# Differential attention with its minima and exponentials two row blocks ahead, and a tanh in place of a sigmoid in the first layer

### What is the reference?

```python
y = jax.nn.gelu(y.reshape(bsz, L, SSM_WIDTH))
y = y * jax.nn.sigmoid(y @ w_glu + b_glu)
```

```python
s = jnp.einsum("bqhcd,bkhcd->bhcqk", qi, k) * scale + bias[None, :, None]
s = jnp.where(rel >= 0, s, -jnp.inf)
p = jax.nn.softmax(s, axis=-1)
w = p[:, :, 0] - lam * p[:, :, 1]
o = jnp.einsum("bhqk,bkhv->bqhv", w, v)
...
o = rmsnorm(o, subln_w) * (1.0 - lam_init)
y_b = o.reshape(b, L, DA_WIDTH) * jax.nn.silu(g)
```

### What was edited?

In `diff_attend` the offset between the step and the block grows by one for three of the engines (`AHEAD = 2`): PE computes in step k the logits of block k+3, DVE the minima of block k+2, ACT the exponentials of block k+2. The logits of the next head's block 0 so stand in step 5, those of block 2 in step 7. `E` has three buffers; `combine` writes its result over the first half of `E`, `W` is gone, `combine` no longer waits for PE's transposes, and `exps` waits for the transposes of three blocks earlier. The mean and the reciprocal on DVE and the square root on ACT are replaced by a logarithm and an exponential on ACT, from a set of functions that holds both and that is loaded once, ahead of the first head. The scaling of `sw` moves from the start of DVE's stream to step 3 of the first head. POOL's and SP's streams keep their order, but for one memset.

In `attend_and_scan` the eight moves on DVE and the eight sigmoids on ACT become eight tanh on ACT, each straight from PSUM and right behind its product, with half the bias; the output of gelu's input is halved, and the product on DVE becomes (tanh + 1)·y.

```diff
@@ attend_and_scan
-                def move_mix(i):
-                    dve.wait_ge(mixed, i + 1)
-                    if i == 0:
-                        dve.wait_ge(bias_ld, DMA)
-                    dve.tensor_scalar(mix[:, i, :], acc[:, :, :].rearrange("p a b -> p (a b)"), bias[:, i // 2:i // 2 + 1], None,
-                                      ALU.add).then_inc(mix_moved, 1)
...
-                    dve.tensor_tensor(yv, yv, mix[:, i, :], ALU.mult).then_inc(gated, 1)
+                    dve.scalar_tensor_tensor(yv, mix[:, i, :], 1.0, yv, ALU.add, ALU.mult).then_inc(gated, 1)
...
+                    if n == HALVE_AT:
+                        dve.wait_ge(bias_ld, DMA)
+                        dve.tensor_scalar(bias, bias, 0.5, None, ALU.mult).then_inc(halved, 1)
...
-                                       ACT.Copy).then_inc(y_moved, 1)
+                                       ACT.Copy, scale=0.5).then_inc(y_moved, 1)
+                    elif MIX <= g:
+                        i = g - MIX
+                        act.wait_ge(mixed, i + 1)
+                        if i == 0:
+                            act.wait_ge(halved, 1)
+                        act.activation(mix[:, i, :], acc[:, :, :].rearrange("p a b -> p (a b)"), ACT.Tanh,
+                                       bias=bias[:, i // 2:i // 2 + 1]).then_inc(mix_moved, 1)
...
-                    if n == SIGMOID_AT:
-                        for i in range(8):
-                            act.wait_ge(mix_moved, i + 1)
-                            act.activation(mix[:, i, :], mix[:, i, :], ACT.Sigmoid).then_inc(gate, 1)
@@ diff_attend
+    AHEAD = 2
+    WEIGHT_STEP = 3
...
-        E = pl.sb("E", [P, 2, 2, L])
-        W = pl.sb("W", [P, 2, L])
+        E = pl.sb("E", [P, 3, 2, L])
...
-                        mm = pe.transpose(pE[:, c, :], W[:, qb % 2, c * P:(c + 1) * P], ident[:, :])
+                        mm = pe.transpose(pE[:, c, :], E[:, m % 3, 0, c * P:(c + 1) * P], ident[:, :])
...
-                        if k + 2 < TT:
-                            logits(h, s, k + 2)
+                        if k + AHEAD + 1 < TT:
+                            logits(h, s, k + AHEAD + 1)
                         elif not last:
-                            logits(h + 1, 1 - s, k + 2 - TT)
+                            logits(h + 1, 1 - s, k + AHEAD + 1 - TT)
...
-                    dve.wait_ge(turned, m + 1)
-                    dve.scalar_tensor_tensor(W[:, qb % 2, 0:w], E[:, qb % 2, 1, 0:w], v[:, 1, 3:4], E[:, qb % 2, 0, 0:w],
+                    dve.scalar_tensor_tensor(E[:, m % 3, 0, 0:w], E[:, m % 3, 1, 0:w], v[:, 1, 3:4], E[:, m % 3, 0, 0:w],
...
-                        if k + 1 < TT:
-                            bias(h, s, k + 1)
+                        if k + AHEAD < TT:
+                            bias(h, s, k + AHEAD)
                         elif not last:
-                            bias(h + 1, 1 - s, 0)
+                            bias(h + 1, 1 - s, k + AHEAD - TT)
...
-                act.wait_ge(sw_in, 1)
+                act.preload_act_table_set(LOG_EXP)
...
-                    act.wait_ge(comb, m + 1)
+                    if m >= 3:
+                        act.wait_ge(turned, m)
...
-                        if k + 1 < TT:
-                            exps(h, k + 1)
+                        if k + AHEAD < TT:
+                            exps(h, k + AHEAD)
                         elif not last:
-                            exps(h + 1, 0)
+                            exps(h + 1, k + AHEAD - TT)
...
-                            root(h - 1, 1 - s)
+                            inverse_root(h - 1, 1 - s)
```

More of the change, by code:

```diff
@@ L4094, in body @@
                     if first:
-                        logits(h, s, 0)
-                        logits(h, s, 1)
+                        for k in range(AHEAD + 1):
+                            logits(h, s, k)
                     for k in range(TT):
-                        if k + 2 < TT:
-                            logits(h, s, k + 2)
+                        if k + AHEAD + 1 < TT:
+                            logits(h, s, k + AHEAD + 1)
                         elif not last:
-                            logits(h + 1, 1 - s, k + 2 - TT)
+                            logits(h + 1, 1 - s, k + AHEAD + 1 - TT)
                         if k in TURN_STEPS and not first:
@@ L4180, in body @@
                     if first:
-                        bias(h, s, 0)
+                        for k in range(AHEAD):
+                            bias(h, s, k)
                     for k in range(TT):
-                        if k + 1 < TT:
-                            bias(h, s, k + 1)
+                        if k + AHEAD < TT:
+                            bias(h, s, k + AHEAD)
                         elif not last:
-                            bias(h + 1, 1 - s, 0)
+                            bias(h + 1, 1 - s, k + AHEAD - TT)
                         combine(h, k)
+                        if k == WEIGHT_STEP and first:
+                            dve.wait_ge(w_ld, DMA)
+                            dve.tensor_scalar(sw[:, :], sw[:, :], 1.0 - LAM_INIT, None, ALU.mult).then_inc(sw_in, 1)
                         if k == 5 and last:
@@ L4239, in move, with inverse_root @@
                     act.activation(ET[:, qb % 2, 0:qb + 1, :], pE[:, 0:qb + 1, :], ACT.Copy).then_inc(moved, 1)
-                def root(h, s):
-                    act.wait_ge(hm, h + 1)
-                    act.activation(hs[:, s, 2, :], hs[:, s, 1, :], ACT.Sqrt).then_inc(hr, 1)
+                def inverse_root(h, s):
+                    if h == 0:
+                        act.wait_ge(eps_set, 1)
+                    act.wait_ge(sqd, 4 * h + 4)
+                    act.activation(hs[:, s, 2, :], hs[:, s, 0, :], ACT.Ln, scale=1.0 / D_V, bias=eps[:, :]).then_inc(hl, 1)
+                    act.wait_ge(hl, h + 1)
+                    act.activation(hs[:, s, 3, :], hs[:, s, 2, :], ACT.Exp, scale=-0.5).then_inc(hi, 1)
                 def move_head(h, i, b):
                     act.wait_ge(h_tr, (h + 2) * PIECES + i + 1)
+                    if (h, i) == (0, 0):
+                        act.wait_ge(sw_in, 1)
                     if i == 0:
@@ L4276, in _ @@
                 keep(D_H - 1, 1, TT - 1)
-                root(D_H - 1, 1)
+                inverse_root(D_H - 1, 1)
                 for i in range(PIECES):
```

29 lines of the change are left out of this document (11 added, 18 removed).

### Where does the old version spend its time?

One profiled execution on the slowest core, in us unless ns is written; L12 is line 12 of the kernel. 1 busy time (PEld: TensorE's weight loads), 2 busy tenths in 40 slices (PEclk: granted clock), 3 DMA queues, 4 the chain that ended last, 5 costly groups with the idle time before them and its releaser, 6 DMA issues. The chain is left out here.

```text
span 3952.8 us, 53313 instructions
## 1 busy us (share of the span) xinstructions
PE 3681.5 (93%) x19688; PEld 3125.7 (79%) x19688; DVE 2559.8 (65%) x4350; ACT 1835.6 (46%) x3390; POOL 1189.8 (30%) x1189
## 2 busy tenths in 40 slices
PE   7999888888999999999999878889999999999898
PEld 6868665767888778788888766778899999999876
DVE  6679683436677676312675568876566776776666
ACT  3256465225333344321444357854545545555444
POOL 1423200132111100211335451100566666666500
PEclk9989898999999999999999999999999999999999
DMA  4322211563567575431235586864211111111064
GB/s 152 114 77 91 94 36 41 186 205 107 186 239 243 200 261 173 145 104 59 71 126 170 167 185 120 162 213 145 85 37 44 53 40 43 47 45 44 22 238 140
DMA packets 348750, 485.37 MB, mean 123 GB/s; under 512 B 45435, under 2 KB 219036, under 8 KB 344636
## 3 DMA queue, kind: packets, MB, share of 16 engines
q1 hardware_dynamic: 311580, 371.33, 29.8%
q0 software_dynamic: 34608, 106.45, 9.3%
q10 hardware_dynamic: 2304, 4.20, 0.3%
HBM read 337.43 MB, written 144.47 MB: 122 GB/s over the span
## 5 line engine op out<-in xcount | busy, mean ns | idle before, releaser
L119 PE MATMUL banks<-l_first_ws,l_XT 128*128 128x256 f32 x2880 | 359.6, 284 | 0.0
L119 PEld LDWEIGHTS banks<-l_first_ws,l_XT 128*128 128x128 f32 x2880 | 348.8, 192 | 0.0
L119 PE MATMUL banks<-l_XT,hg_ws 128*128 128x512 f32 x1440 | 343.1, 394 | 0.0
L119 PEld LDWEIGHTS banks<-l_XT,hg_ws 128*128 128x128 f32 x1440 | 266.6, 188 | 52.5
L4623 DVE TENSOR_TENSOR hg_DD<-hg_Q,hg_DD 128x256 f32<-128x256 f32 x224 | 204.8, 914 | 73.4 <-ACT hg_DD L4696 73.3
L4770 POOL TENSOR_TENSOR hg_DD<-hg_BB 128x256 f32<-128x256 f32 x224 | 174.2, 778 | 258.7 <-PE banks L4523 133.1
L119 PE MATMUL even_bank<-l_first_ws,l_XT 128*128 128x512 f32 x888 | 206.2, 390 | 3.2 <-PEq L909 1.9
L119 PE MATMUL even_bank<-even_ws,l_XT 128*128 128x512 f32 x876 | 204.4, 390 | 0.0
L119 PEld LDWEIGHTS even_bank<-l_first_ws,l_XT 128*128 128x128 f32 x888 | 166.2, 188 | 40.8 <-issue 6.0
L119 PEld LDWEIGHTS even_bank<-even_ws,l_XT 128*128 128x128 f32 x876 | 163.9, 188 | 34.0
L119 PE MATMUL am_g_acc<-l_XT,am_ws 128*128 128x512 f32 x768 | 176.1, 392 | 0.0
(11 more groups left out here) (742 smaller groups left out, 9276.9 us busy)
## 6 DMA issues: line engine op xcount, KB each, us to landing
l_first_raw<-in_odd_w_in SPq DMA_DIRECT2D x64, 512.0 KB, 5.4
l_first_raw<-in_even_w_in SPq DMA_DIRECT2D x16, 1024.0 KB, 5.4
l_room_tiles<-hidden SPq DMA_DIRECT2D x63, 256.0 KB, 7.3
da_first_X<-q_k_hi POOLq DMA_DIRECT2D x24, 512.0 KB, 7.7
da_first_X<-q_k_lo POOLq DMA_DIRECT2D x24, 512.0 KB, 13.0
l_room_tiles<-y_even SPq DMA_DIRECT2D x45, 256.0 KB, 5.9
ffn_y<-in_w_ffn_down SPq DMA_DIRECT2D x22, 512.0 KB, 4.6
weight_sums_w_ffn_down<-ffn_y SPq DMA_DIRECT2D x11, 1024.0 KB, 4.4
```

Of the source, the lines that this page charges most:

```text
L119: mm = pe.matmul(out, lhs(p, k), rhs(q, k), start=start and i == 0, stop=stop and i == n - 1, skip_group_check=skip)
```

### How fast was the old version?

| | |
|---|---|
| median of 3 runs | 3955.59 us (3950.69 to 3956.8) |
| the profiled execution | 3954.61 us |
| its span, first to last instruction | 3952.8 us |
| mean granted TensorE clock | 0.966 |
| the tail of `attend_and_scan` | up to the issue of the last store at 716.85 |
| differential attention | about 2371 to 2626 |

### What was expected?

PE, busy 93% of the span, was taken as the bound; in the differential attention no engine was full, DVE nearest. −6.9 − 4.35 + 5.6 + 0.55 + 4.8 = −0.3 gave 3954.3, predicted as 3955 us; 8-in-10 range 3937 to 3967.

### Faster or slower?

About level: a run takes 0.22% more time than it did.

The changed kernel takes 3962.7 us (median of 8 runs, 3959.11 to 3968.61) against 3953.71 for the kernel before (8 runs, 3949.58 to 3961.63): a ratio of 1.0022, 95% interval 1.0012 to 1.0032. It is slower by 9.0 us, or 0.2%, where 3955 and "no change" were forecast.

The account below looks back on a forecast made before the run.

Parts of the forecast that it names:

- the two ends of the attention: Differential attention, up to head 2's first logits and from head 7's to the last store: −4.35 and +0.55 us.
- the five intervals: Differential attention, first logits of head 2 to head 7: 157.2 against 151.62 us, +5.6, plus 4.8 for clock falls.
- The loop through X: Differential attention: first logits, store, loads of the following X, landing; no head under 31.0 us, against 30.3 before.
- The lookahead in a head that waits for nothing: Differential attention: deeper lookahead takes 1.5 us off an unbound head, giving 28.8; bounds 0 to 2.1.
- the lookahead buys nothing: Differential attention: `S` keeps two buffers, so no gain; only the ends move, by 3.0 us: 3958; chance 0.06.
- The clock: PE's pauses at X: two of five followed by a clock fall of 2.4 us each, +4.8; bounds 0 and +12.0.
- The second rival: First logits of heads 3 to 7: every pause at X costs the clock, 13.75 us, not 4.8; 3964; chance 0.17.
- four or more of five: Differential attention: number of pauses at X followed by a clock fall from which the 3964 us case decides.
- The table loads and the root off the path: ACT in each head of the differential attention: removing them gains nothing, as ACT is idle a fifth of a head.
- The tail of the sparse attention: Whole block of sigmoids and two table loads on ACT goes: −6.9 us; bounds −3.2 and −8.9.
- The third rival: Sparse attention's tail: the sigmoids' block pays only for PE's pause, −3.2 us; 3959; chance 0.10.
- a store at 713 or later: Sparse attention's tail: sign that only PE's pause is gained; forecast was near 710 in place of 716.85.

Follow-up runs that it names:

- x_first: The changed kernel with POOL issuing the six loads of head h+3's X ahead of head h's store; 3945.56 us, ratio 0.9975.
- before_x_first: The kernel before with only the loads of X issued ahead of the store on POOL; 3956.87 us, ratio 1.0004.
- turn_first_two: x_first with PE's transposes of block k ahead of its products with the values of block k-1; 3935.42 us, ratio 0.9950.
- best: The changed kernel with one block of lookahead (AHEAD = 1) and the loads of X ahead of the store; 3938.16 us, ratio 0.9961.
- fill_pause: The changed kernel with eight extra 128x512 products on PE ahead of the wait for X of heads 3 to 7; 3956.32 us, ratio 1.0007.
- tables_only: ahead_one with the exponential buffers, W and waits of the kernel before, keeping the one function table and later scaling; 3941.12 us, ratio 0.9958.
- ahead_one: The changed kernel with only the lookahead taken back (AHEAD = 1); 3937.73 us, ratio 0.9959.
- tanh_only: The kernel before with only the tanh part of the change, in the sparse attention's tail; 3950.22 us, ratio 0.9989.

### Why was the prediction wrong, step by step?

The forecast sum missed by 12.3 us in the profiled executions: 7.3 at the two ends of the attention, 3.2 in the five intervals, 1.7 in the scatter ahead of the tail and 0.1 in the tail.

*The loop through X* was right. Forecast were heads not under 31.0, with the store 8.1 behind the first logits; behind a pause at full clock it stood 7.94 behind. First load to use of X took 18.9 to 21.3, 100.6 for the five against 99.3 by the forecast's terms. x_first shows that the loop is the cause, before_x_first that it did not bind before.

*The lookahead in a head that waits for nothing* is the step that failed with the largest price: "I take 1.5, so 28.8 a head". In this order of PE's work it buys nothing (29.41 against 29.29; with the order of turn_first_two it is worth 0.34), and the rival "the lookahead buys nothing" had 0.06. The waits of the earlier trace rows were read as time that goes when their cause goes; they turned into waits for PE (9.7 in place of 4.2 in five heads). In the five intervals this was hidden, since the loop binds at 31.0 either way. At the two ends it was not: they were forecast at −3.8 together and came to +3.5. That the 1.5 did not come twice is 3.0 of the 7.3. Against best, x_first is 3.6 longer there, with no wait for X, so the lookahead probably cost time at the ends on top; since before and before_x_first differ there by 2.6, its size is not fixed, and the cause was not tried apart. The clock behind head 7's pause is about 0.6 (the store 9.54 behind the first logits, against 8.97 in x_first).

*The clock* was a step with the right price and the wrong count. "I take two of five, +4.8, since these pauses are shorter than the one that shows a fall" failed: the pauses were 1.67 to 4.13, and four of five were followed by a fall. Only four of the pauses lie in the loop, for head 7's stands behind the last interval; two of them cost about 2.5 each and one 1.6, 6.6 in all by fill_pause, against 4.8. The second rival came true by the point that it named, four or more of five, but that its time of 3964 is 1.3 from the median is luck: it had 13.75 for the clock in the loop, and the ends, which it did not doubt, made up for the difference. The rule that the Trainium skill gives in "TensorE: Matmul & The Clock Gate", section "HAM oscillation — how this bites in real kernels", bursts that start cold behind each wait for a transfer, agrees with three pauses here (3.00, 3.21 and 4.13, with first logits of 1.08 to 1.11); behind 1.67 and 2.50 the logits still took 0.66.

*The table loads and the root off the path* failed in the other direction: "off the path: ACT is idle for a fifth of a head" costed at nothing what is worth, with the two DVE operations, 0.83 a head (tables_only), about 6.6 over eight heads. A mean idle share said nothing on whether the loads stand ahead of exponentials that DVE waits for; the earlier trace rows showed that wait, at 10.1 us. The loop hid this gain in the five intervals.

*The tail of the sparse attention* came out as forecast, −6.8 against −6.9, but partly by luck. The clock that comes back with PE's pause of 3.24 was in the bounds alone: the twelve products with the values behind it took 3.72 before and 2.75 now, and the last sixteen start 8.5 earlier. The 1.7 that these then lose at a lower clock was not in the forecast at all, and no cause of it was shown. The third rival is ruled out by the stretch behind the last product with w_glu; its own sign, a store at 713 or later, could not tell, since with the tanh the store stood at 707.29 to 717.73 in the profiled executions.

So the change is a gain and a larger loss. By the profiles the gain is 6.8 in the tail and 6.4 in the stage (the one function table above all; 247.5 in best against 253.9), and by the medians of best and ahead_one 15. The loss is 23.5 in the stage (271.0 against 247.5): 19.4 through the place of one group of logits in the loop, which x_first takes back, and 4.1 that the lookahead loses without the loop.

### What carries over to other kernels?

Before a lookahead is deepened, follow what the moved instruction is the first user of: here the next head's logits came a step closer to the loads that feed them, and the loads hung on a store that had not moved. A wait that ends when its cause goes is only gained if the next engine in the circle has time as well; take the circle's limit by steps, not the mean busy share of a head. Where the pause is bound to stay, work that fills it can be cheaper than none, since here it kept PE's clock in four heads of five. And compare two executions from a point just ahead of the edit, not from the start of the span.

### What was not expected of the hardware?

Idling cost more than work: eight extra products of 128x512 in each pause made the kernel 6.4 us faster, with a granted clock of 1.00 in place of 0.90. Pauses of nearly the same length had different ends: behind 1.67 the clock fell late, behind 2.50 not at all, behind 3.00 at once; and in two heads of tanh_only it fell behind waits of no more than 1.73, such as other heads have without a fall. And three table loads of 1.28 us on an engine that was idle for a fifth of the time made a head 2.3 us longer.
